# Four modulation blocks beside the second feed-forward matmul, multiplied by VectorE

## The diff under test

The block order of the linear map is rearranged. `ff2_0` takes nine blocks in place of eight: five of A tiles (20 tiles, before 32) and four D blocks. `rec_in_b` takes three blocks of A tiles (12 tiles, before 16), and its string starts with a main tile. The pieces and running sums of the first three new D blocks lie in the upper half of `gate`, those of the fourth in the head of `R`, where the feed-forward's hidden rows have been read for the last time. The pieces of the first new D block begin eight main tiles before the end of `ff1_0`.

```diff
--- before.py
+++ after.py
@@ -83,21 +83,25 @@
 ADA = [(0, b, "cols") for b in (0, 4, 1, 5, 2, 6)] + [(0, 8, "gate"), (0, 3, "cols"), (0, 7, "cols")]
 ADA += [(0, b, "gate") for b in range(9, 12)] + [(0, b, "cols") for b in range(12, 20)]
 
-ADA += [(1, b, "cols") for b in range(8)] + [(0, b, "gate") for b in range(20, 24)]
-ADA += [(1, b, "cols") for b in range(12, 16)] + [(1, b, "gate") for b in range(8, 12)]
-ADA += [(1, b, "cols") for b in range(16, 20)]
+ADA += [(1, b, "cols") for b in range(8)] + [(0, b, "gate") for b in range(20, 22)]
+ADA += [(1, b, "cols") for b in range(12, 16)] + [(0, b, "gate") for b in range(22, 24)]
+ADA += [(1, 16, "cols")] + [(1, b, "gate") for b in range(8, 12)]
+ADA += [(1, b, "cols") for b in range(17, 20)]
 ADA += [(1, b, "gate") for b in range(20, 24)]
 
 
 ATT_ADA = (12, 13, 14, 15)
 
 
-NORM_FILL = {"ff1_0": 20, "rec_in_a": 36, "ff1_1": 44}
+NORM_FILL = {"ff1_0": 20, "rec_in_a": 37, "ff1_1": 44}
 
 
 
 FF1_ADA, FF1_DIRECT = (7, 10, 13, 16, 24, 27, 30, 33, 41, 44, 47, 50), (20, 37, 54)
 LAST_DIRECT = (20, 37)
+
+FF2_ADA = (0, 2, 4, 6, 9, 13, 17, 21, 26, 30, 34, 38, 43, 44, 45, 46, 47, 49, 51, 53)
+FF2_DIRECT = (7, 24, 41, 58)
 
 
 def layout(n, ada, direct):
@@ -117,9 +121,9 @@
     ("att_in_3", "att_in", "MAMAMAAMAMAAMAMMM"),
     ("att_out", "att_out", "A" * 12 + "MAAM" + "A" * 6 + "MMM" + "AAMAMAM" * 3 + "MM"),
     ("ff1_0", "ff1_0", "MAAAAMAAMAMAM" + layout(64, FF1_ADA, FF1_DIRECT)[5:]),
-    ("ff2_0", "ff2_0", "AMM" * 28 + "AM" * 4 + "MMMM"),
+    ("ff2_0", "ff2_0", layout(64, FF2_ADA, FF2_DIRECT)),
     ("rec_in_a", "rec_in_a", "MAAAAMAAMAMAM" + "AM" * 8 + "MMM"),
-    ("rec_in_b", "rec_in_b", "AAM" * 2 + "AM" * 12 + "MM"),
+    ("rec_in_b", "rec_in_b", "M" + "AM" * 12 + "MMM"),
     ("rec_out", "rec_out", "M" * 16),
     ("ff1_1", "ff1_1", "MAAAAMAAMAMAM" + layout(64, (), LAST_DIRECT)[5:]),
     ("ff2_1", "ff2_1", "M" * 64),
@@ -235,7 +239,11 @@
         pick = window[:, 0:NG * 32].rearrange("p (g k) -> p g k", g=NG)
         decay_cols = vec_a[:, 0:2 * KC]
         hidden = R[:, :].rearrange("p (c t) -> p c t", t=NG * T)
-        direct_sums, pieces = (R[:, o:o + 1024].rearrange("p (a n) -> p a n", a=2) for o in (14336, 15360))
+        DIRECT_IN = {
+            "hidden_tail": tuple(R[:, o:o + 1024].rearrange("p (a n) -> p a n", a=2) for o in (14336, 15360)),
+            "gate": tuple(gate[:, g, 1024:2048].rearrange("p (a n) -> p a n", a=2) for g in range(NG)),
+            "hidden_head": tuple(R[:, o:o + 1024].rearrange("p (a n) -> p a n", a=2) for o in (0, 1024)),
+        }
         qkv = R[:, 0:NG * QKV_W].rearrange("p (g n) -> p g n", g=NG)
         o = NG * QKV_W
         ctx_k = R[:, o:o + 1280].rearrange("p (h d) -> p h d", d=HD)
@@ -440,6 +448,11 @@
         def last_direct(section):
             return max(b for b in DIRECT if DIRECT[b][0] == section)
 
+        def direct_home(b):
+            if DIRECT[b][0] != "ff2_0":
+                return "hidden_tail"
+            return "hidden_head" if b == last_direct("ff2_0") else "gate"
+
         def ada_rows_of(b):
             return 32 * NG if b in DIRECT else P
 
@@ -512,11 +525,15 @@
                 if i < 2:
                     if DIRECT[b][0] == "ff1_0":
                         sp.wait_ge(pv_done, 4)
+                    elif DIRECT[b][0] == "ff1_1":
+                        sp.wait_ge(scanned, KC)
+                    elif direct_home(b) == "gate":
+                        sp.wait_ge(x_ready, 4)
                     else:
-                        sp.wait_ge(scanned, KC)
+                        sp.wait_ge(lo_ready, 2 * (m0("ff2_0") + 33) + 2)
                 if n >= 2:
                     sp.wait_ge(piece_used, n - 1)
-                sp.dma_start(pieces[:, i % 2, :], W_ada[layer][i // TILE][:, i % TILE, col * BLK:(col + 1) * BLK])\
+                sp.dma_start(DIRECT_IN[direct_home(b)][1][:, i % 2, :], W_ada[layer][i // TILE][:, i % TILE, col * BLK:(col + 1) * BLK])\
                     .then_inc(piece_landed[i % 2], 16)
 
             pieces_with = {ms[m - 2].p + NRAW: PIECE_AT[m] for m in PIECE_AT}
@@ -630,7 +647,8 @@
             pool.wait_ge(xt_ready, 3 * KC // 2)
             for it in range(4):
                 rg_loads(it)
-                ada_loads(SEC["rec_in_b"][0].b + it)
+                if it < 3:
+                    ada_loads(SEC["rec_in_b"][1].b + it)
             ada_loads(NORM_FILL["ff1_1"])
             norm_rsqrts(3)
             pool.wait_ge(state_rows_ready, 1)
@@ -665,6 +683,7 @@
 
             def ada_direct(b):
 
+                direct_sums = DIRECT_IN[direct_home(b)][0]
                 pe.wait_ge(piece_used, DIRECT[b][1])
                 pe.wait_ge(ada_freed, b)
                 for g in range(NG):
@@ -1400,7 +1419,7 @@
 
             def direct_product(b, i, n, g):
 
-                sums = direct_sums
+                sums, pieces = DIRECT_IN[direct_home(b)]
                 if g == 0:
                     dve.wait_ge(piece_landed[i % 2], 16 * (n // 2 + 1))
                     if i:
```

## What the kernel has to compute

```python
def adaln(cond, w, b):                      # w: 2048 x 12288, one for each layer
    m = jax.nn.silu(cond) @ w + b           # cond: one row for each group
    return split(m, 6)                      # shift, scale, gate of mixer; the same of feed-forward

for layer in range(2):                      # mixer: attention in layer 0, recurrent in layer 1
    h = rmsnorm(y, g_pre_mix) * (1 + scale_m) + shift_m
    y = y + gate_m * rmsnorm(mixer(h), g_post_mix)
    h = rmsnorm(y, g_pre_ffn) * (1 + scale_f) + shift_f
    y = y + gate_f * rmsnorm(relu(h @ w1) ** 2 @ w2, g_post_ffn)    # w1: 2048 x 8192, w2: 8192 x 2048
```

## The kernel as it stood

| what | value |
|---|---|
| runs | 2418.97, 2421.76, 2423.07 us; median 2421.76 us |
| span of the profiled execution | 2419.6 us, mean granted clock of TensorE 0.990 |
| TensorE matmul busy | 2332.6 us (96%) |
| VectorE busy | 1514.9 us (63%) |
| ScalarE busy | 1054.8 us (44%) |
| chain that ended last | TensorE 86%, VectorE 5%, DMA 4%, ScalarE 2% |
| A tile matmuls (L662) | 1376 records of 612 ns, 8 records a tile |
| one product of a piece with one group's condition (L1411) | 747 ns, 150 of them |
| split of half a main tile on VectorE (L1350) | 1222 ns, 712 of them |

### Profiler output for the unedited kernel

The page is one execution under the profiler, slowest core; times in us unless marked ns, Lnnn a source line. Parts: engine busy times, 40 slices in busy tenths (PEclk is TensorE's granted clock), DMA queues, the critical chain, the costliest instruction groups (busy, mean ns, idle before and its releaser), DMA issues.

```text
span 2419.6 us, 30515 instructions
## 1 busy us (share of the span) xinstructions
PE 2332.6 (96%) x12167; PEld 1826.3 (75%) x12167; DVE 1514.9 (63%) x2090; ACT 1054.8 (44%) x1404; POOL 82.1 (3%) x139
## 2 busy tenths in 40 slices
PE   6999999999999999999999999899999999999997
PEld 2766666678888887777776777677888888888886
DVE  3455754477677755555446757776877765555555
ACT  2432343344343444444434357744444444445443
POOL 2000000000000000000000011000000000000000
PEclk9999999999999999999999999999999999999999
DMA  8899887877777667777786977646767656555652
GB/s 306 305 335 334 314 318 270 313 262 259 247 278 250 238 196 262 262 261 256 260 291 216 326 247 248 209 163 215 269 221 239 197 178 193 193 191 183 208 192 105
DMA packets 306110, 593.21 MB, mean 245 GB/s; under 512 B 21008, under 2 KB 21264, under 8 KB 305712
## 3 DMA queue, kind: packets, MB, share of 16 engines
q1 hardware_dynamic: 300016, 576.91, 69.4%
q0 software_dynamic: 5952, 14.36, 1.9%
HBM read 587.76 MB, written 3.42 MB: 244 GB/s over the span
## 4 chain that ended last, share of the span: by engine, by line
PE 86%; DVE 5%; DMA 4%; ACT 2%; issue 1%; SPq 1%; POOL 0%; DVEq 0%; ACTq 0%; POOLq 0%
PE bank L725 23%; PE bank L715 15%; PE bank L717 14%; PE bank L716 14%; PE bank L727 11%; PE bank L662 5%; DVE w_lo L1350 2%; DMA raw<-in_w_ada 2%; PE bank L869 1%; PE bank L700 1%; DMA raw<-in_w_att_in 1%; DMA bias_rows<-in_b_ada 1%; ACT w_hi L1046 1%; PE bank L742 1%; DMA raw<-in_w_att_out 1%
## 5 line engine op out<-in xcount | busy, mean ns | idle before, releaser
L1350 DVE TENSOR_TENSOR w_lo<-raw,w_hi 128x1024 fp32r<-128x1024 f32 x712 | 864.0, 1222 | 415.1 <-ACT w_hi L1046 411.3
L1046 ACT ACTIVATE w_hi<-raw 128x1024 fp32r<-128x1024 f32 x712 | 744.0, 1055 | 780.2 <-PE bank L727 323.0
L725 PE MATMUL bank<-xt,w_hi 128*128 128x512 f32 x2560 | 915.3, 402 | 11.0 <-DVE w_lo L1350 9.6
L727 PE MATMUL bank<-xt,w_lo 128*128 128x256 f32 x2560 | 719.0, 281 | 0.0
L715 PE MATMUL bank<-w_hi,xt 128*128 128x512 f32 x1568 | 623.2, 397 | 19.1 <-DVE w_lo L1350 17.1
L716 PE MATMUL bank<-w_lo,xt 128*128 128x512 f32 x1568 | 612.7, 391 | 0.0
L717 PE MATMUL bank<-w_hi,xt 128*128 128x512 f32 x1568 | 612.6, 391 | 0.0
L725 PEld LDWEIGHTS bank<-xt,w_hi 128*128 128x128 f32 x2560 | 482.9, 189 | 158.3 <-issue 25.9
L727 PEld LDWEIGHTS bank<-xt,w_lo 128*128 128x128 f32 x2560 | 485.7, 190 | 0.5
L715 PEld LDWEIGHTS bank<-w_hi,xt 128*128 128x128 f32 x1568 | 295.2, 188 | 142.3 <-issue 50.1
L717 PEld LDWEIGHTS bank<-w_hi,xt 128*128 128x128 f32 x1568 | 295.2, 188 | 62.9
(11 more groups left out here) (192 smaller groups left out, 942.4 us busy)
## 6 DMA issues: line engine op xcount, KB each, us to landing
raw<-in_w_ff SPq DMA_DIRECT2D x512, 512.0 KB, 4.7
raw<-in_w_ada SPq DMA_DIRECT2D x344, 512.0 KB, 6.8
raw<-in_w_att_in SPq DMA_DIRECT2D x72, 512.0 KB, 5.4
raw<-in_w_rec_in SPq DMA_DIRECT2D x64, 512.0 KB, 6.1
R<-in_w_ada SPq DMA_DIRECT2D x80, 256.0 KB, 5.5
raw<-in_w_att_out SPq DMA_DIRECT2D x32, 512.0 KB, 6.4
raw<-in_w_rec_out SPq DMA_DIRECT2D x32, 512.0 KB, 4.3
gain_rows<-in_g_post_mix POOLq DMA_DIRECT2D x8, 256.0 KB, 5.0
```

The lines of the kernel that those rows point to most:

```text
L725: nc.tensor.matmul(ps[m][:, :], w_hi[:, h, k, m * P:(m + 1) * P], xt[:, c, :], start=(begin and k == 0), stop=False)
L727: mm = nc.tensor.matmul(ps[m][:, 0:NG * T], w_lo[:, h, k, m * P:(m + 1) * P], xt[:, c, 0:NG * T], start=False, stop=(end and k == 1))
L1046: nc.scalar.activation(w_hi[:, n % NSPLIT, :, :], raw[:, T4.p % NRAW, 2 * q:2 * q + 2, :], ACT.Copy)\
L1350: V.tensor_tensor(w_lo[:, n % NSPLIT, :, :], raw[:, T4.p % NRAW, 2 * q:2 * q + 2, :], w_hi[:, n % NSPLIT, :, :].bitcast(fp32), ALU.subtrac ...
```

## A guess before measuring

TensorE was taken to bound the second feed-forward matmul, and a chain through the bias load to cross the recurrent projection's gate half. 11 + 9 = 20 us off 2421.8 gave 2402 us, range 2391 to 2412.

## On the chip

Run time went down by 0.81%.

The changed kernel took 2401.46 us (median of six runs, 2399.04 to 2408.97), the kernel before 2421.81 us (six runs, 2418.97 to 2424.47). The ratio is 0.9919, 95% interval 0.9909 to 0.9929: 20 us less, 17 to 22 us by the interval. The profiled execution of the changed kernel spans 2407.2 us; it belongs to the slowest of the six runs (2408.97 us).

The account below looks back on a forecast made before the run.

Parts of the forecast that it names:

- TensorE bounds the second feed-forward matmul: Second feed-forward matmul: TensorE busy 40.00 of 40 us, so work removed is time removed if VectorE delivers split weights in time.
- Net 11 us there: Second feed-forward matmul: twelve tiles at 1.2 us leave (14 us), four pick matmul pairs at 0.8 us come in (3 us).
- VectorE's 96 us of products: Second feed-forward matmul: VectorE pays 64 x 2 x 0.747 = 96 us over about 390 us; no new gaps expected.
- The forecast's 31: Second feed-forward matmul: the products lift VectorE's busy time from 22 to about 31 of 40 us.
- The rival: Products or piece loads make TensorE wait 0.4 us at each of 64 tiles: 26 us lost, 2428 us; slower given 0.07.
- 9 us in the recurrent projection: Gate half of the recurrent projection: bias-load wait goes, four tiles go (5 us); 9 us counted for both, not 15.

Follow-up runs that it names:

- bias wait put back: The changed kernel with rec_in_b's 12 tiles in the places of the kernel before and bias loads of the same blocks; 2407.28 us, ratio 0.9931 to the kernel before.

## Review

### Why the prediction was right

The forecast was 2402 us and the measured median is 2401.46 us. The 20 us have two main causes. In `ff2_0`, the second feed-forward matmul of layer 0, TensorE has no gap, and four blocks went from its tiles to products on VectorE: `ff2_0` got 8.0 us shorter (389.23 to 381.28 us from its first matmul). In the recurrent layer's stretch four tiles left TensorE, and the waits for bias loads, 14.8 us in all, went away: 11.7 us shorter (384.9 to 373.3). That the forecast came within 1 us is in part luck: it counted 11 us for the first, 3 too many, and 9 for the second, nearly 3 too few.

*TensorE bounds the second feed-forward matmul, so tiles taken away are time taken away.* Right. It was busy in 340.00 of 340 us from 900 to 1240 us, before and after. With four of the eight blocks there turned into pieces, which VectorE multiplies, and nothing else changed, the kernel took 2407.09 us (ratio 0.9936, interval 0.9919 to 0.9953) and both feed-forward matmuls together shrank by 13.3 us. With the changed kernel's pieces turned back into tiles it took 2413.14 us and they grew by 12.9 us.

*Net 11 us there: 12 tiles at 1.2 us out, and in come four pairs of pick matmuls, which sum a block's products over the partitions, at 0.8 us each.* The mechanism was right, one size was off and one term left out. The tile costs 1.19 us, but the pair also costs 1.19 us, not 0.8, so the four pairs are 4.8 us, not 3. The ninth block's small matmuls were not counted; they add about 1 us (with all nine blocks as tiles `ff2_0` took 5.6 us more than before, of which four tiles are 4.8). That makes 8.5 us, and 8.0 were measured.

*VectorE's 96 us of products fit beside it.* Right: VectorE rose from 21.5 to 30.0 of 40 us from 900 to 1240 us, and no matmul waited there for split weights. (The forecast's 31 is a slip: 96 us over 390 us on top of 22 is 32.) The rival, in which products or piece loads make TensorE wait 0.4 us at each main tile, did not occur: TensorE's weight loads waited for VectorE 7.4 us in all after and 10.7 us before.

*9 us in the recurrent projection: the wait for the bias load goes, and four tiles go.* Right in kind, 9 where the profiles show 11.7; two profiles of unchanged code differ by 4 us there, so the difference in size is not settled. Both parts are real.

The wait: with all tiles kept and only the bias loads issued ahead of the recurrent weights, the kernel took 2413.84 us against 2422.96, and the stretch 378.1 us against 384.9 and 380.9 in the two profiles with the old recurrent code. So the wait is worth 3 to 7 us by the profiles (6 to 13 by the interval of the whole times), though its three occurrences add up to 14.8 us. The forecast had the chain run over the bias load once in each of three blocks; it did, but only the last time cost much. With the loads issued first, the part of the second half of the input projection with the first two waits got 0.6 us shorter (76.0 to 75.3 us), and the part with the third 3 to 5 us (40.8 and 38.6 to 35.4). Where a wait is removed the next path decides, and over the first two blocks another path, mostly over TensorE, was as long.

The four tiles: without the wait, the stretch with 16 tiles took 378.1 us and the changed kernel's with 12 took 373.3. The 4.9 us are close to 4 x 1.19, but this is one pair of profiles, and the order of tiles differs too. With the wait in place the four tiles gave 2.6 or 6.6 us (380.9 or 384.9 to 378.3), by which profile of the old code is taken. How the 11.7 us divide between wait and tiles is thus known to a few us only.

The bias load itself moves 8 KB, and in the three waits of the kernel before it took 5.4 to 6.6 us to land, with the DMA engines 64 to 76% busy in those windows. The Trainium skill, page "DMA: Bandwidth & Descriptors", section "Anatomy of one DMA — SWDGE (gpsimd) path", gives about 2.0 us plus the bytes at 436 GB/s for one load by this path; this trace shows more than twice that, and the measured time decides. The cure in the changed kernel was no faster load (still 5.3 us, median of the four there) but a sum that is wanted three main tiles later; issuing the load ahead of its neighbours did it too.

### What to carry to other kernels

Before counting what a removed instruction saves, measure the gap it leaves in its engine's timeline, from start to start of its neighbours; the listed durations overlapped here and would have given four times the time for a tile. Where the chain of waits crosses a small load that one engine issues behind other loads, look at when its consumer needs it: issuing it earlier, by exchanging two lines, was worth 3 to 7 us here by the profiles, about as much as four tiles of TensorE work. Do not count the waits by their length, though: there were 14.8 us of them on the chain, and for two of the three another path was as long. Work can move to an engine that is 55% busy beside one that never stops, as long as the busy engine's inputs keep their lead; compare a stretch of the same kernel that already runs so.

### What the runs showed of the hardware

Two fp32 matmuls with 32 output rows each, in different 32-row groups of a bank, occupy TensorE as long as four: 1.05 against 1.06 us, and 1.19 us with the gaps at both ends. The gaps are the same too: the first of them starts 0.32 us after the main matmul ahead (0.227 in a row of main matmuls), and the second main matmul behind starts 0.34 us after the first. The Trainium skill, page "TensorE: Matmul & The Clock Gate", section "Part 3: Packing small matmuls — row/col tiling", says that matmuls which leave part of the array idle can run concurrently in it, with the output of each in its own 32 partitions. The trace agrees: the listed durations of a tile's eight records, 0.6 us each, add up to 4.8 us, and they pass in 1.06 us. So a pair, with half the matmuls of a tile, saved nothing against it.

The clock of TensorE was at its higher level, 2.4 GHz (granted share 1.00), in every 40 us of `ff2_0` before and after; it played no part there. In the recurrent stretch it did. Windows of the kernel with the bias wait put back, behind its last wait (length, busy time by engine, clock, DMA share, GB/s):

```profile
1506.00:1513.30 7.30, 4.63 (x26) 3.80 (x24) 7.13 (x15) 4.83 (x9) 1.41 (x2) 1.00 0.65 187
1513.30:1520.10 6.80, 5.47 (x17) 4.72 (x18) 6.04 (x13) 4.38 (x5) 0.00 (x0) 0.50 0.45 118
1520.10:1530.00 9.90, 9.90 (x56) 8.64 (x56) 6.63 (x15) 7.66 (x14) 1.41 (x2) 1.00 0.42 135
```

TensorE was busy 4.63 of 7.30 us while VectorE worked off its queue; then its granted clock was at the lower level, 1.2 GHz, and matmuls of one line on its chain started 0.64 us apart instead of 0.35. The kernel before shows the same behind its last wait (busy 9.04 of 12.50 us, then granted 0.50 from 1561.5 to 1568.3 us). Over the whole recurrent stretch the clock was at the lower level for 17.1 us before (13.7 us in the other profile of the old recurrent code) and 13.7 us after the change, 13.7 us with the bias loads first and 20.5 us with the wait put back. So a part of what the last wait costs is the slower clock behind it; by the two spacings, 6.8 us at the lower level cost at most about 3 us, an estimate.
